# Spreading the early projections over ten query blocks, with a new ring for u and four places for turned weights

### Which function is being tuned?

```python
q, k, v, u, gate_pre = split(rms_norm(x, norm1_g) @ w_in)
g_pool, g_sb = split(sigmoid(gate_pre + b_gate))
a = pool_mixer(u, pool_mix, pool_scale)      # trailing means over 2/4/8/16 tokens
# per head and block of 128 queries, over the whole key prefix (8 heads of 64, 2048 + 16 tokens):
z = qb @ kb.T / 8
w = where(mask, exp(log_sigmoid(z) + log_stick), 0)   # log_stick: reverse cumulative sum of log_sigmoid(-z)
s = w @ vb
x = x + (g_pool * (a @ w_branch_pool) + g_sb * (s @ w_branch_sb)) @ w_out
x = x + swiglu(rms_norm(x, norm2_g))
```

### What was edited?

`MERGE = 10` sets the block with which late fills begin. All early fills, the queries of tiles 3 and 4 among them, are spread over blocks 0 to 9, and late ones begin at step 6 of block 10; q now comes before k in a tile. The ring of u moves from FB to WB[0:4096], so both first gate slabs are loaded behind the last band, and the wait of the transposes at block 8 for that band goes. In blocks 0 to 7 each of the two places for turned weights is cut in two, and the transposes of a unit wait for the product four units back instead of two.

```diff
@@ -123,6 +123,7 @@
 
 LAG = 3
 LEAST = 580
+MERGE = 10
 TAIL_BANKS = [0, 1, 2, 3, 5, 6]
 
 
@@ -179,7 +180,7 @@
             if i == 2 or self.l > 0:
                 early += [(1.73, ('v', kb, None)) for kb in tile_kbs(i)]
         for i in (3, 4):
-            early += [(1.73 * share(i), (kind, i, m)) for kind in ('k', 'q') for m in range(4)]
+            early += [(1.73 * share(i), (kind, i, m)) for kind in ('q', 'k') for m in range(4)]
         for i in (3, 4):
             early += [(1.73, ('v', kb, None)) for kb in tile_kbs(i)]
         early += [(1.73, ('u', kb, None)) for kb in tile_kbs(0)]
@@ -190,13 +191,11 @@
                     early.append(ahead[g])
                 early.append((0.5 * share(i), ('band', i, g)))
             early += ahead[3:]
-        queries = [f for f in early if f[1][0] == 'q' and f[1][1] > 2]
-        spread(of(0, 8), [f for f in early if f not in queries], LEAST)
-        spread(of(8, 9)[:8], queries)
+        spread(of(0, MERGE), early, LEAST)
         late = [((1.73 if (half, i) == ('gb', 4) else 2.6) * share(i), (half, n, i))
                 for tiles in ((0, 1, 2), (4, 3)) for n in range(8) for i in tiles
                 for half in ('ga', 'gb')]
-        spread(of(9, 17)[4:-9], late)
+        spread(of(MERGE, 17)[6:-9], late)
         return steps
 
     def unit_fills(self, u, head):
@@ -302,7 +301,7 @@
 
         def wt(u, hh, kbs, nq):
 
-            o = u % 2 * WT_N + hh * (WT_N // 2)
+            o = u % 2 * WT_N + hh * (WT_N // 2) + (u // 2 % 2 * 1024 if kbs <= 8 else 0)
             return FB[:, o:o + kbs * nq].rearrange("p (k t) -> p k t", t=nq)
 
         def half(item, h, kept):
@@ -358,8 +357,8 @@
 
         def U(kb, c0, c1, nk):
 
-            o = kb % 8 // 2 * 2176 + 1024 + kb % 2 * 512
-            return FB[0:nk, o + c0:o + c1]
+            o = kb % 8 * 512
+            return WB[0:nk, o + c0:o + c1]
 
 
         @block.tensor
@@ -1124,11 +1123,8 @@
 
             def load_gate_slab(l, k):
                 off = k % 2 * GATE_N
-                if k == 0:
-                    pool.wait_ge(mm_done, ('q', l, 4, 3))
-                elif k == 1:
-                    pool.wait_ge(mm_done, ('u', l, 16))
-                    pool.wait_ge(mm_done, ('q', l, 4, 3))
+                if k < 2:
+                    pool.wait_ge(mm_done, ('band', l, 4, 3))
                 else:
                     n, i = PLANS[l].last_of_slab[k - 2]
                     pool.wait_ge(mm_done, ('gs' if i == 4 else 'bs', l, n, i))
@@ -1154,7 +1150,7 @@
                 pool.wait_ge(pool_done, ('blank', l))
 
                 plan = PLANS[l]
-                slabs = {plan.unit_of['q', 4, 3]: [0, 1]}
+                slabs = {plan.unit_of['band', 4, 3]: [0, 1]}
                 for k in range(2, 16):
                     n, i = plan.last_of_slab[k - 2]
                     slabs.setdefault(plan.unit_of['gb', n, i] - 2, []).append(k)
@@ -1291,11 +1287,9 @@
                             if kind == 'gb' and b < 4:
                                 keep_merged(l, a, b)
                         continue
-                    if u >= 2:
-                        sp.wait_ge(mm_done, ('av', l, u - 2))
-                    if kb == 8 and hp == 0:
-
-                        sp.wait_ge(mm_done, ('band', l, 4, 3))
+                    back = 4 if kb < 8 else 2
+                    if u >= back:
+                        sp.wait_ge(mm_done, ('av', l, u - back))
                     for hh in range(2):
                         if hh == 1:
                             for kind, a, b in PLANS[l].unit_fills(u, 1):
```

### What does the profiler show before the change?

The page is one execution under the profiler, slowest core; times in us unless marked ns, Lnnn a source line. Parts: engine busy times, 40 slices in busy tenths (PEclk is TensorE's granted clock), DMA queues, the critical chain, the costliest instruction groups (busy, mean ns, idle before and its releaser), DMA issues.

```text
span 2131.7 us, 36864 instructions; the slowest of 8 cores (2104.1 to 2131.7 us)
## 1 busy us (share of the span) xinstructions
PE 1961.5 (92%) x13037; PEld 1064.9 (50%) x13168; DVE 1247.6 (59%) x1413; ACT 814.1 (38%) x1387; POOL 668.4 (31%) x439
## 2 busy tenths in 40 slices
PE   5999799787989999999999989899879899999997
PEld 3444455334545565565554445544454556565563
DVE  2366798878465344344534658899946644434355
ACT  3666555455231111111555655555533111111144
POOL 1155688667200000010004557777832000000000
PEclk9999999998999999999999989999979999999999
DMA  9244898996943033071222449899788123033012
GB/s 201 57 86 82 145 159 150 120 161 126 253 70 60 1 60 60 1 122 28 80 79 52 77 89 156 155 155 168 137 205 161 16 45 60 1 60 60 1 51 109
DMA packets 389265, 205.80 MB, mean 97 GB/s; under 512 B 300128, under 2 KB 366816, under 8 KB 389088
## 3 DMA queue, kind: packets, MB, share of 16 engines
q1 hardware_dynamic: 339696, 127.84, 29.2%
q0 software_dynamic: 49392, 75.60, 22.1%
HBM read 182.85 MB, written 23.10 MB: 97 GB/s over the span
## 4 chain that ended last, share of the span: by engine, by line
PE 76%; DVE 7%; issue 5%; DMA 4%; ACT 3%; SPq 2%; POOL 1%; DVEq 0%; ACTq 0%; POOLq 0%
PE psb L628 27%; PE psb L643 15%; PE psb L418 5%; PE psb L612 4%; PE psb L403 4%; DVE X L1011 4%; PE psb L526 4%; PE psb L547 3%; PE psb L496 3%; PE psb L469 3%; SPq L1305 2%; PE psb L533 2%; PE psb L556 2%; DMA MIX<-w_in 2%; PE psb L390 1%
## 5 line engine op out<-in xcount | busy, mean ns | idle before, releaser
L1011 DVE TENSOR_TENSOR_SCAN X<-X,psb 128x656 f32<-128x656 f32 (+16 forms) x264 | 619.0, 2374 | 129.2 <-ACT X L810 129.2
L628 PE MATMUL psb<-H,MIX 128*128 128x512 bf16 (+3 forms) x3476 | 621.2, 337 | 2.3
L628 PEld LDWEIGHTS psb<-H,MIX 128*128 128x128 bf16 x3520 | 344.4, 98 | 267.1 <-issue 0.2
L1174 POOL TENSOR_TENSOR X<-X 128x272 bf16<-128x272 f32 (+16 forms) x198 | 389.6, 1970 | 192.7 <-DVE X L1011 115.4
L872 ACT ACTIVATE FB<-psb 128x384 f32<-128x384 f32 (+3 forms) x220 | 112.3, 513 | 695.0 <-PE psb L628 670.5
L1052 DVE TENSOR_TENSOR MIX<-FB,psb 128x384 bf16<-128x384 f32 (+3 forms) x220 | 127.9, 582 | 415.6 <-PE psb L628 412.5
L643 PE MATMUL psb<-MIX 128*128 128x384 bf16 (+3 forms) x1748 | 316.6, 339 | 14.0 <-DVE MIX L1052 13.4
L810 ACT ACTIVATE X<-psb 128x800 f32<-128x800 f32 (+10 forms) x356 | 289.1, 833 | 86.5 <-PE psb L469 44.8
L1064 DVE TENSOR_TENSOR X<-X,psb 128x384 f32<-128x384 f32 (+3 forms) x480 | 273.3, 582 | 50.4 <-PE psb L643 32.1
L643 PEld LDWEIGHTS psb<-MIX 128*128 128x128 bf16 x1760 | 173.3, 99 | 150.0 <-issue 15.0
L1204 POOL DMA_DIRECT2D MIX<-w_ffn_in x24 | 21.2, 889 | 660.9 <-PE psb L643 624.4
(11 more groups left out here) (101 smaller groups left out, 1521.4 us busy)
## 6 DMA issues: line engine op xcount, KB each, us to landing
WB<-w_gates POOLq DMA_DIRECT2D x32, 768.0 KB, 7.6
MIX<-w_ffn_in POOLq DMA_DIRECT2D x20, 1024.0 KB, 11.8
MIX<-w_ffn_out POOLq DMA_DIRECT2D x10, 1024.0 KB, 17.3
X<-xT SPq DMA_DIRECT2D x4, 2048.0 KB, 32.7
X<-xT SPq DMA_DIRECT2D x4, 1536.0 KB, 22.2
MIX<-w_in POOLq DMA_DIRECT2D x4, 1024.0 KB, 31.0
WB<-w_out POOLq DMA_DIRECT2D x4, 1024.0 KB, 12.3
x_spill<-X SPq DMA_DIRECT2D x2, 2048.0 KB, 7.7
```

What stands on the lines that cost most here:

```text
L628: ins = e.matmul(PS(b[gu], 0, t1 - t0), lhsT=MIX[:, o_:o_ + 128], rhs=H(kc, t0, t1), start=kc == 0, stop=kc == 7)
L1011: e.tensor_tensor_scan(out=left, data0=left, data1=PS(7, 0, 1, 0, nq).to_broadcast([nq, n]), initial=1.0, op0=ALU.mult, op1=ALU.add).then_ ...
L1174: e.tensor_tensor(out=weights(u, hh, nq)[:, 0:n], in0=stick(u, nq)[:, hh, 0:n], in1=stick(u, nq)[:, hh, 1:n + 1], op=ALU.subtract).then_in ...
```

### What were the times without the change?

| what | value |
|---|---|
| median of 3 runs, slowest core | 2139.43 us (2131.77 to 2141.99) |
| the profiled execution | 2133.19 us, span 2131.7 us on core 6 |
| spans of its eight cores | 2104.1 to 2131.7 us |
| TensorE busy | 1961.5 us, 92% |
| VectorE busy | 1247.6 us, 59% |
| ScalarE busy | 814.1 us, 38% |
| GpSimd busy | 668.4 us, 31% |
| logits (L469) and products with v (L496) | 115.9 and 116.9 us of TensorE |
| scans (L1011) | 619.0 us of VectorE |

### What did the forecast say?

TensorE was taken to bound the kernel up to the border, with VectorE and TensorE both nearly full behind it. Winning 9 us less some 4 gives 5 us a layer, 10 in all: 2130 us, range 2106 to 2156.

### Did it help?

The edit cost 0.98% of the run time.

The changed kernel takes 2160.11 us (median, 2159.16 to 2161.17) against 2139.77 us: ratio 1.0098, 95% interval 1.0078 to 1.0117. It is slower by 1%, and outside the forecast range (2106 to 2156).

What follows compares the result with a forecast made beforehand.

Steps and rivals of the forecast that it cites:

- The idle time that was to be won: Behind the border: TensorE idles 9.2 of 100 us, 20 us a layer; 9 of them won as VectorE work leaves.
- moved TensorE work wins nothing in itself: Late stretch loses 9 us of TensorE work, early stretch gets 9 us longer; only TensorE's idle time can be won.
- the border's stall moves but stays: At the border: TensorE's 6.9 us wait for the first gate slab stays, the slab again loaded behind the last early fill.
- new idle time that the forecast put into the early stretch: Before the border: some 4 us a layer of new TensorE idle time, as VectorE's share rises there.
- The four places bring nothing of their own: Blocks 0 to 7: TensorE hardly waits for the transposes' queue, so four places for turned weights bring about nothing.
- The way to the other side: Slab loads and stores crowd beside slower transposes; border and later turns each lose 6 us more a layer: 2152 us; slower 0.23.

### Why was the prediction wrong?

The main cause of the measured +1% (ratio 1.0098, 1.0078 to 1.0117) is the border at block 10. With the border put back at block 9, each late fill in its old step, and the ring of u in WB, the later gate slabs, the order and the four places for turned weights kept, the kernel took 2141.21 us, a ratio of 1.0006 (0.9984 to 1.0028). The loss shows where the gate work is now packed more densely: idle time of TensorE in blocks 12 and 13 rose by 7.9 us in layer 0 and 4.3 in layer 1, mean of eight cores, out of 14.5 us of growth in both attentions, and TensorE's clock fell.

**The idle time that was to be won, 9 us a layer in the stretch behind the border: wrong, and the step that failed.** The forecast read 9.2 us of TensorE idle in 100 us behind the border, put it down to a full VectorE, reckoned 20 us a layer, and counted on winning 9 of them in a late stretch with fewer scans. Instead idle time in blocks 10 to 15 rose from 18.7 to 31.7 us in layer 0 and from 16.1 to 30.8 in layer 1, mean of eight cores, the border's stall of 6 to 9 us included, which now lies in these blocks. The cause that the forecast read holds: with the scans of blocks 10 to 16 cut in half in the kernel before, TensorE's idle time in blocks 10 to 13 fell from 11.6 to 2.4 us in layer 0, mean of eight cores. But the change took no scan out of those blocks. Scans stay in their block; it only put more gate work beside them, 29 pieces instead of 24 in blocks 12 and 13, and most of them need a product from VectorE, in VectorE's order behind scans. On core 3 TensorE waited 5.3 us for such products in blocks 12 and 13 of layer 0 before and 8.1 after; with the scans cut in half it did not wait for them at all. So the very wait that was to shrink grew. On core 1, which had no long stall, blocks 10 to 15 kept VectorE's work (195.3, then 199.6 us) and got 24.2 us more of TensorE's busy time, and became 36.3 us longer. In blocks 14 and 15, where there was least idle time, it stayed at 3.4 us (2.6 before), though VectorE's share fell from 95% (73.75 of 78.00 us) to 87% (75.31 of 86.80): a lower share is not yet won time.

**That moved TensorE work wins nothing in itself, and the border's stall moves but stays: right.** On core 1 blocks 0 to 9 became 26.8 us shorter, of which 19.5 were TensorE work that now lies behind; only 7.3 were idle time, the border's stall above all, which moved along: idle in blocks 8 and 9 fell from 9.3 to 0.8 us and rose in blocks 10 and 11 from 5.6 to 9.2. The some 4 us a layer of new idle time that the forecast put into the early stretch were 2.3 us in blocks 0 to 7 of layer 0 and none in layer 1, mean of eight cores.

**What the forecast did not see: the wait of GpSimd for a slab's place.** GpSimd asks for the next gate slab, 768 KB of gate weights, in its own order, between the weights of two units, and stands there until TensorE has used the old slab for the last time. The new spacing put that last use into the last step of a unit at two places of each layer, three of the four in blocks 12 and 13. The waits of GpSimd at this load grew from 11.7 to 31.5 us between 300 and 400 us of the span on core 7, the longest from 3.3 to 13.2 us, and idle time of TensorE in blocks 12 and 13 from 6.0 to 13.9 us in layer 0 and from 6.6 to 10.9 in layer 1. With the load asked for one unit later in such cases the waits were 5.6 us, and blocks 12 and 13 were 7.2 and 3.5 us shorter, about half of what the two attentions had lost. But the kernel took 2168.0 us (ratio 1.011), no less than 2160.11, as two cores then had transposes held up in block 15 of layer 1, up to 47.48 us for three; the mean of the eight cores fell by some 5 of 22 us. The wait is shown as one part of the loss, not as its whole. The idle time that remained in blocks 12 and 13, 10.2 and 8.6 us, is on core 3 mostly the wait for VectorE's products: 9.1 us of it in layer 0 and 7.6 in layer 1.

**TensorE's clock.** The forecast had no term for it. Granted clock in blocks 10 and 11 of layer 0, mean of eight cores, was 1.00 and became 0.88, in blocks 12 and 13 1.00 and 0.94, so the same matmuls took longer just where TensorE had most to do; 1.00 is 2.4 GHz, and 0.50 its lower level, 1.2 GHz. Over the whole program the same 13168 matmuls kept TensorE busy for 1970.9 us before and 1976.4 us after (mean of the six cores whose records are complete in both traces): 5.5 of the 23 us that the mean core lost, beside idle time. In 20 us in which the slowest core's TensorE was busy for 1.10, the clock was 0.50. The Trainium skill says the same on the page "TensorE: Matmul & The Clock Gate", Part 1: an idle TensorE runs at 1.2 GHz and a busy one at 2.4. By that rule a wait also slows the matmuls around it. The trace agrees: in blocks 12 and 13 of layer 0 the clock was 0.94 with 13.9 us of idle time, 0.98 with 10.2 us when the slab was asked for later, and 1.00 with 6.0 us before.

**The four places bring nothing of their own: right.** With them undone, the border at block 10 kept, the ratio was 1.0115 (1.0079 to 1.0151) and the mean core took 2140.2 to 2144.8 us, against 2142.2 to 2145.1 with them.

**The way to the other side was named, with a reason that holds in part.** The forecast gave 2152 us if slab loads and stores, pressed into less time beside slower transposes, cost 6 us more a layer at the border and 6 more later (on top of its 2130 that makes 2154, not 2152). At the border two cores did wait long for a transpose beside the slabs, 22.6 and 15.5 us, though idle time of blocks 8 to 11 hardly grew in the mean (15.9 to 15.1 us in layer 0, 15.3 to 17.0 in layer 1). Behind it the DMA share in blocks 12 and 13 fell (0.91 to 0.75 on core 1); what grew there, by 7.9 and 4.3 us, were waits in the order of GpSimd and of VectorE. Taking one slab out of the crowd at the border did not help either: with the second slab asked for two units later the kernel took 2178.25 us, ratio 1.0185 (1.0158 to 1.0212), and TensorE waited 6.8 us for that slab on core 1.

**What stays open.** No run has the border at block 10 with the gate work spread as thinly as before, so the place of the border and the density behind it are shown to cost the 1% together, and not each by itself. What decides on which core a transpose is held up was not settled either.

### What carries over to other kernels?

When fills are moved out of a stretch, ask for every engine what stays in the stretch that receives them: work that is tied to its block does not leave, and idle time per block does not shrink because a share falls. A wait in an engine's own order, such as a load behind the last use of a buffer, has a price that depends on the step in which that use falls; after any change to a spacing, look up the longest single wait at each such load again. If the slowest core's time jumps from edit to edit, compare the mean of the cores too: over 13 executions of the kernel before, the slowest core spread over 15 us and the mean over 9. With the gate slab asked for a unit later the mean was 2137.5 to 2141.1 us against 2142.2 to 2145.1, which the slowest core hid.

### What did the runs show of the hardware?

Transposes and gate slabs that were under way together took very different times: in the changed kernel three transposes beside two slabs held the transposes' queue for 25.69 us on core 2 and for 12.30 us on core 1, same program and same place; with the slabs asked for a unit later, three transposes took 47.48 us once beside slab loads in block 15. The slabs are asked for by GpSimd and the transposes by SyncE. The Trainium skill, page "DMA: Bandwidth & Descriptors", section "Issuing engines are not separate DMA queues", says that transfers started by either run on the same 16 engines and interleave; the trace agrees, with a median landing of 24.4 us for those two slabs on core 2 where the page of this kernel has 8.7 as the median. Such stalls were on core 2 in the changed kernel, on cores 1 and 5 with the slabs asked for later, and on core 1 with two places for turned weights, and one of these cores was the slowest each time. That the meeting of slabs and transposes is what makes them so long is argued from this and not shown by a run of its own.
